# Branch B's gate path projected inside the gated MLP, and the second norm's shift on VectorE

## The diff under test

The eight tiles of z_b are no longer computed in a block ahead of z_c. They are spread over the steps of the gated MLP: one in step 4, one in step 6, two each in steps 7 and 8, one each in steps 9 and 10. The three places in a step are behind the input projections, behind the spatial mixing (sv), and behind the transposes (ocT). Their weights no longer use slot 0; they are loaded, once the convolution is done, into a part of the arena in which the scan later gathers its output (oacc). ScalarE does the SiLU of the tiles in the same steps. The shift of the second norm is added by VectorE right behind its scaling, with one xs buffer for two, and TensorE takes each block's transposes one block earlier. The weight loads of the second layer are no longer interleaved with GpSimd's adds.

```diff
+        zb_w = Region(arena, TOP, at_o + 8192).buf([8, 512], BF16)
...
+        zb_at = {4: (1, 0, 0), 6: (1, 0, 0), 7: (1, 1, 0), 8: (0, 1, 1), 9: (0, 0, 1), 10: (0, 1, 0)}
...
 # TensorE
             def norm_hT(tb):
-                w.wait_ge(*pool_norm.at("hb", tb))
+                w.wait_ge(*dve_norm.at("hb", tb))
...
             def c_mlp(l):
                             x.then_inc(*pe_c.up((name, l, t), ("used", l, name)))
+                    for j, hf in zb_tiles(t, 0):
+                        z_tile(l, "zb", pe_b, act_b, j, hf)
...
                         x.then_inc(*pe_c.up(("sv", l, tb)))
+                    for j, hf in zb_tiles(t, 1):
+                        z_tile(l, "zb", pe_b, act_b, j, hf)
...
                         x.then_inc(*pe_c.up(("ocT", l, tb), ("c_end", l)))
+                    for j, hf in zb_tiles(t, 2):
+                        z_tile(l, "zb", pe_b, act_b, j, hf)
...
             def gdn(l):
+                w.wait_ge(*act_b.at("z", l, "zb", 3, 1))
...
-                    if l == 0 and tb >= 3:
-                        norm_hT(tb - 3)
+                    if l == 0 and tb >= 2:
+                        norm_hT(tb - 2)
                 if l == 0:
-                    norm_hT(5)
                     silu_zT(1, "za", pe_a, act_a, (0,))
...
                 gab_proj(l)
-                silu_zT(l, "zb", pe_b, act_b)
                 silu_zT(l, "zc", pe_c, act_c)
...
 # ScalarE
             def c_mlp(l):
-                for tb in range(8):
+                for tb in range(8 + 3):
...
+                    if tb >= 8:
+                        zb_silu(l, tb)
+                        continue
...
+                    zb_silu(l, tb)
...
                 phase_a(l)
-                silu_zT(l, "zb", 4, act_b, pe_b)
                 decays(l)
...
 # VectorE
             def norm_xs(tb):
                 norm_root(1, tb)
+                stt(xs, x32[:, tb, :], stat[:, 8 + tb:9 + tb], g_row, ALU.mult, ALU.mult).then_inc(*dve_norm.up(("xs", tb)))
+                w.wait_ge(*dve_norm.now())
                 if tb >= 2:
-                    w.wait_ge(*pool_norm.at("hb", tb - 2))
-                stt(xs[tb % 2], x32[:, tb, :], stat[:, 8 + tb:9 + tb], g_row, ALU.mult, ALU.mult).then_inc(*dve_norm.up(("xs", tb)))
+                    w.wait_ge(*pe_norm.at("hT", tb - 2))
+                tt(hb[tb % 2], xs, s_row, ALU.add).then_inc(*dve_norm.up(("hb", tb)))
...
 # GpSimd
+                w.wait_ge(*pe_b.at("pc", l, 23))
+                pool.dma_start(out=zb_w, in_=w_in[l][:, O_ZB:O_ZB + 512].rearrange("(k p) c -> p k c", p=128)).then_inc(*d_zb.up(("zb", l)))
                 first = [g_decay(l, 0, d) for d in range(2)]
...
-                pool.tensor_tensor(out=hb[tb % 2], in0=xs[tb % 2], in1=s_row, op=ALU.add).then_inc(*pool_norm.up(("hb", tb)))
```

More of the change, by code:

```diff
@@ L138, in emit @@
             signal("dve_" + s) for s in ("mod", "norm", "a", "attn", "b", "c", "gdn", "merge"))
-        pool_a, pool_gdn, pool_b, pool_c, pool_norm = (signal("pool_" + s) for s in ("a", "gdn", "b", "c", "norm"))
+        pool_a, pool_gdn, pool_b, pool_c = (signal("pool_" + s) for s in ("a", "gdn", "b", "c"))
         d_const, d_tab, d_row, d_rowp, d_y = (signal("d_" + s, 16) for s in ("const", "tab", "row", "rowp", "y"))
@@ L143, in emit @@
         d_wm = signal("d_wm", 16)
+        d_zb = signal("d_zb", 16)
         d_w = [signal("d_w%d" % i, 16) for i in range(4)]
@@ L345, in emit @@
         g_row, s_row = r.buf([1024]), r.buf([1024])
-        xs = [r.buf([1024]) for _ in range(2)]
+        xs = r.buf([1024])
         hb = [x[:, 512:1024].bitcast(BF16) for x in (scr, scr2)]
@@ L356, in emit @@
             WT["wkv", c] = (2 + c, 1, 1024, lambda l, c=c: w_ukv[l][c * 128:(c + 1) * 128])
-        WT["zb"] = (0, 8, 512, lambda l: w_in[l][:, O_ZB:O_ZB + 512])
         for k in range(3):
@@ L371, in emit @@
             WT["wo", hh] = ((0, 2)[hh], 8, 512, lambda l, hh=hh: w_o[l][:, hh * 512:(hh + 1) * 512])
+        zb_w = Region(arena, TOP, at_o + 8192).buf([8, 512], BF16)
         def wview(name):
+            if name == "zb":
+                return zb_w
             slot, kch, ncols, _ = WT[name]
@@ L378, in wland @@
         def wland(l, name):
+            if name == "zb":
+                return d_zb.at("zb", l)
             return (d_wkv[name[1]] if name[0] == "wkv" else d_w[WT[name][0]]).at("w", l, name)
@@ L389, in is_early, with zb_tiles @@
             return n == 0 and oc_ < 4
+        zb_at = {4: (1, 0, 0), 6: (1, 0, 0), 7: (1, 1, 0), 8: (0, 1, 1), 9: (0, 0, 1), 10: (0, 1, 0)}
+        def zb_tiles(t, place):
+            n = sum(sum(zb_at.get(i, (0, 0, 0))) for i in range(t)) + sum(zb_at.get(t, (0, 0, 0))[:place])
+            return [(i % 4, i // 4) for i in range(n, n + zb_at.get(t, (0, 0, 0))[place])]
         def cd(s_, d):
@@ L483, in norm_hT, with z_tile @@
                 x.then_inc(*pe_norm.up(("hT", tb)))
+            def z_tile(l, name, done, act, j, hf):
+                wz = wview(name)
+                ps = bank(MM, ("z", l, name, j, hf), act, ("z", l, name, j, hf))
+                w.wait_ge(*wland(l, name))
+                if l == 0:
+                    w.wait_ge(*dve_norm.at("hT", l, hf * 4 + 3))
+                w.wait_ge(*act_norm.at("hT", l, hf * 4 + 3))
+                for kc in range(8):
+                    i = pe.matmul(out=ps[:], lhsT=wz[:, kc, j * 128:(j + 1) * 128], rhs=hT[:, kc, hf * 512:(hf + 1) * 512],
+                                  start=(kc == 0), stop=(kc == 7))
+                i.then_inc(*done.up(("z", l, name, j, hf), ("used", l, name)))
             def silu_zT(l, name, done, act, halves_=(0, 1)):
-                wz = wview(name)
                 for hf in halves_:
                     for j in range(4):
[L489 to L497, removed]
+                        z_tile(l, name, done, act, j, hf)
             def a_F0(l, n):
@@ L1015, in norm1, with z_tile @@
                         norm_hT(t - 2)
+            def z_tile(l, name, br0, done, pe_, j, hf):
+                w.wait_ge(*pe_.at("z", l, name, j, hf))
+                act.activation(out=brT[:, br0 + j, hf * 512:(hf + 1) * 512], in_=MM.tile("z", l, name, j, hf)[:],
+                               func=AF.Silu).then_inc(*done.up(("z", l, name, j, hf)))
             def silu_zT(l, name, br0, done, pe_):
@@ L1019, in silu_zT @@
                     for j in range(4):
-                        w.wait_ge(*pe_.at("z", l, name, j, hf))
-                        act.activation(out=brT[:, br0 + j, hf * 512:(hf + 1) * 512], in_=MM.tile("z", l, name, j, hf)[:],
-                                       func=AF.Silu).then_inc(*done.up(("z", l, name, j, hf)))
+                        z_tile(l, name, br0, done, pe_, j, hf)
             def a_sqq(l, n):
@@ L1183, in c_mlp, with zb_silu @@
                     act.activation(out=gv[tb % 2], in_=MM.tile("cv", l, tb)[:], func=AF.Gelu_apprx_tanh).then_inc(*act_c.up(("cv", l, tb)))
+                    zb_silu(l, tb)
+            def zb_silu(l, t):
+                for place in range(3):
+                    for j, hf in zb_tiles(t, place):
+                        z_tile(l, "zb", 4, act_b, pe_b, j, hf)
             def decays(l):
@@ L1899, in user @@
                 k = name if isinstance(name, str) else name[0]
-                return {"mod": pe_mod, "za": pe_a, "wA0": pe_a, "wA1": pe_a, "wuq": pe_a, "zb": pe_b, "qkv": pe_b,
+                return {"mod": pe_mod, "za": pe_a, "wA0": pe_a, "wA1": pe_a, "wuq": pe_a, "qkv": pe_b,
                         "zc": pe_c, "cu": pe_c, "cv": pe_c, "br": pe_merge, "gl": pe_merge, "wo": pe_merge}[k]
@@ L2058, in pool_program @@
             for l in range(2):
[L2059 to L2069, removed]
+                for name in ("za", "wA0", "wA1", "wuq", ("wkv", 0), ("wkv", 1)):
                     load(l, name)
@@ L2083, in pool_program @@
                     load_half(1, 0, None)
-                    load(l, "zb")
                     for k in range(1, 8):
```

## What the kernel has to compute

```python
h = _rms(x, norm_g) * (1 + scale) + shift
(cq, ckv, krope, z_a, qkv_b, ga, gb, z_b, cu, cv, z_c, gl) = split(h @ w_in)
o_a = attention(cq, ckv, krope)                    # branch A
o_b = _rms(delta_net(silu(conv(qkv_b)), ga, gb))   # branch B, forward and backward scan
u, v = gelu(cu), layer_norm(gelu(cv))              # branch C, gated MLP in chunks of 128 positions
o_c = u * (einsum('gpq,bnqgc->bnpgc', w_s, v) + b_s)
br = stack([o_a * silu(z_a), o_b * silu(z_b), o_c * silu(z_c)])
y = sum(sigmoid(gl) * (br @ w_branch)) @ w_o
x = x + gate * y
```

## Where the time went without the edit

| | before |
|---|---|
| time, median of 3 runs | 1449.55 us (1448.47 to 1450.01) |
| the profiled execution: its own time, span | 1450.66 us, 1449.1 us |
| PE (TensorE) busy | 1267.7 us (87%) |
| DVE (VectorE) busy | 865.7 us (60%) |
| ACT (ScalarE) busy | 697.9 us (48%) |
| POOL (GpSimd) busy | 414.1 us (29%) |
| the chain that ended last | PE 67%, DVE 11%, issue 7%, ACT 7%, DMA 4%, POOL 2% |

### Profiler output for the unedited kernel

How to read it: one execution, slowest core, us unless ns; L and a number is a source line. 1 busy time by engine, 2 the same in 40 slices (tenths; PEclk the granted TensorE clock), 3 DMA queues, 4 the chain that set the end, 5 groups by cost and what they waited for, 6 DMA issues and landing times.

```text
span 1449.1 us, 34951 instructions; the slowest of 8 cores (1441.6 to 1449.1 us)
## 1 busy us (share of the span) xinstructions
PE 1267.7 (87%) x13032; PEld 789.0 (54%) x13116; DVE 865.7 (60%) x1534; ACT 697.9 (48%) x1350; POOL 414.1 (29%) x520
## 2 busy tenths in 40 slices
PE   3777899988799988999967879999887999889998
PEld 3444344565478877544433534346645878764443
DVE  1458588353855566545593859954455656663557
ACT  2469887545244443322234879955443444432220
POOL 1134111152545443200033530004344454421000
PEclk9899899999899999999988979999999999999999
DMA  9913666161000004566415234023400000155452
GB/s 189 198 34 46 74 73 88 20 88 16 15 3 17 18 3 74 89 101 87 56 20 84 55 39 69 1 33 45 60 1 16 17 4 18 33 87 77 70 87 117
DMA packets 83028, 80.59 MB, mean 56 GB/s; under 512 B 7856, under 2 KB 75568, under 8 KB 82864
## 3 DMA queue, kind: packets, MB, share of 16 engines
q0 software_dynamic: 62656, 58.04, 29.1%
q1 hardware_dynamic: 20208, 20.31, 4.6%
HBM read 125.62 MB, written 10.75 MB: 94 GB/s over the span
## 4 chain that ended last, share of the span: by engine, by line
PE 67%; DVE 11%; issue 7%; ACT 7%; DMA 4%; POOL 2%; SPq 0%; DVEq 0%; ACTq 0%; POOLq 0%
PE pp L913 9%; PE pp L818 5%; PE pp L495 5%; PE pp L824 5%; PE pp L904 4%; PE pp L592 4%; PE ps L629 3%; DMA x<-xin 3%; PE ps L913 3%; DVE arena L1325 3%; DVE arena L1333 2%; PE pp L680 2%; PE pp L662 2%; DVE scr L1543 2%; PE pp L505 2%
## 5 line engine op out<-in xcount | busy, mean ns | idle before, releaser
L1138 ACT ACTIVATE arena<-pp 128x1024 bf16<-128x1024 f32 x160 | 161.6, 1023 | 23.6 <-PE pp L592 17.1
L913 PE MATMUL pp<-hT,wr 128*128 128x512 bf16 x580 | 138.6, 379 | 0.6
L1325 DVE TENSOR_TENSOR arena<-pp,arena 128x512 f32<-128x512 f32 (+2 forms) x121 | 79.0, 653 | 90.0 <-ACT arena L1287 83.2
L1543 DVE RECIPROCAL scr<-ps 64x512 f32<-64x512 f32 x32 | 107.4, 3355 | 32.1 <-PE ps L629 31.6
L1287 ACT ACTIVATE arena<-pp 128x512 f32<-128x512 f32 x74 | 44.2, 597 | 150.3 <-PE pp L913 146.6
L592 PE MATMUL pp<-arena 100*128 100x512 bf16 x320 | 99.3, 394 | 9.3 <-ACT arena L1138 3.4
L1336 DVE TENSOR_REDUCE arena<-scr 128x8 f32<-128x768 f32 (+2 forms) x68 | 49.2, 743 | 79.0 <-ACT scr L1165 75.9
L629 PE MATMUL ps<-arena 128*128 128x512 bf16 x308 | 94.3, 386 | 1.6 <-issue 0.4
L913 PEld LDWEIGHTS pp<-hT,wr 128*128 128x128 bf16 x592 | 57.8, 98 | 69.4
L1895 POOL DMA_DIRECT2D wr<-w_in x32 | 28.8, 903 | 200.6 <-PE pp L904 94.9
L495 PE MATMUL pp<-hT,wr 128*128 128x512 bf16 x303 | 72.2, 394 | 6.2 <-ACT hT L1006 4.5
(11 more groups left out here) (364 smaller groups left out, 3113.6 us busy)
## 6 DMA issues: line engine op xcount, KB each, us to landing
wr<-w_in POOLq DMA_DIRECT2D x28, 1024.0 KB, 11.9
wm<-w_mod POOLq DMA_DIRECT2D x16, 512.0 KB, 7.5
wr<-w_br POOLq DMA_DIRECT2D x6, 1024.0 KB, 12.4
wr<-w_mod POOLq DMA_DIRECT2D x4, 1024.0 KB, 25.9
x<-xin SPq DMA_DIRECT2D x8, 512.0 KB, 27.4
wr<-w_o POOLq DMA_DIRECT2D x4, 1024.0 KB, 12.5
y<-x SPq DMA_DIRECT2D x8, 512.0 KB, 2.6
nckv<-arena SPq DMA_DIRECT2D x16, 128.0 KB, 1.7
```

Source lines behind the costliest of these rows:

```text
L913: x = pe.matmul(out=gl[:], lhsT=wgp[:, kc, (oc_ % 4) * 128:(oc_ % 4 + 1) * 128], rhs=hT[:, kc, hf * 512:(hf + 1) * 512], start=(kc == 0), ...
L1138: act.activation(out=PT[idx % 3], in_=SP2.tile("S", l, idx)[:], func=AF.Exp, scale=SC).then_inc(*act_attn.up(("PT", l, idx)))
L1325: return dve.tensor_tensor(out=out, in0=in0, in1=in1, op=op)
L1543: dve.reciprocal(out=rden[own], in_=po[ones]).then_inc(*dve_attn.up())
```

## Forecast, written ahead of the run

TensorE was taken to bound the gate block, VectorE the MLP tail's waits and the change of layers. From 1449.55 us, 2 x (13.3 - 5.5) = 15.6 and 3.9 us were subtracted, giving 1430 us, range 1421 to 1441.

## On the chip

The kernel now needs 1.5% less time.

The changed kernel takes 1427.05 us (median of 4 runs, 1426.86 to 1429.66) against 1449.01 us for the kernel before on the same chip: ratio 0.9849, 95% interval [0.9835, 0.9863], 22 us less. The profiled execution took 1427.04 us, its slowest core 1425.4 us. Executions in which the cores of one die ran at a lower granted clock than the rest, and took longer, are left out here and in all that follows.

A forecast was written before the change was run, and what follows sets the result against it.

The forecast's parts named there:

- 13.3 us a layer goes from the gate stage: Between attention and branch C's projection: removing eight gapless TensorE tiles, 13.8 us, takes 13.3 us a layer off the chain.
- The half microsecond that stays: Gate stage: about 0.5 us a layer remains, as ScalarE's decay arithmetic loses its cover and holds up the next banks.
- about +5.5 us a layer in the gated MLP: Gated MLP: the returning tiles add about 3 us ahead and 3 us behind the last input projection, less 0.5 for clock.
- The piece behind the last input projection: Gated MLP tail: six tiles and seven short groups need about 13.5 us where the tail took 10.5, another 3 us.
- the two tiles ahead of it: Gated MLP: two tiles push back the last input projection by nearly their full length, about 3 us.
- keeps a higher clock, perhaps 0.5 us a layer: Gated MLP tail: once filled, it should keep a higher clock than 0.70, returning perhaps 0.5 us.
- VectorE's pace at the change of layers: Change of layers: 1.7 us goes, an add of about 1.3 comes; 0.4 us a block, 2.8 by the seventh.
- The handoff to TensorE behind it: Change of layers: the handoff behind VectorE's seventh block shortens by 1.1 us, within about 3.9 us gained.
- ScalarE's table loads delay the MLP: Gated MLP: table loads and all eight tiles delay it in full, 13.8 + 5.1 us, giving 1457 us; slower got 0.06.

## Afterwards

### Why the prediction was right

The main cause: the eight tiles of branch B's gate path, 13.8 us of TensorE a layer, went from a stage where TensorE had no gap to one where it waited for VectorE, and there they cost only 4.6 and 4.1 us: in the first layer TensorE's waits for VectorE in that stage fell from 11.2 to 2.5 us (slowest cores), and its mean granted clock rose from 0.89-0.94 to 0.97-1.00. With the tiles moved and the norm's shift left on GpSimd the kernel took 1431.62 us against 1448.22 us, about 17 of the 22 us; with the norm changed and the tiles left in place it took 1445.08 us, 3 us less. With the same tiles in one block behind the gated MLP, everything else as in the change, that stage took 66.9 and 67.9 us in place of 54.7 and 55.0, and the kernel 1455.14 and 1456.16 us in place of 1427.05. The forecast was 1430 us, the measured time 1427.05, a gain of 22 us in place of 19.5. Point by point:

- Forecast: 13.3 us a layer goes from the gate stage. Measured 13.1 and 13.3 us. The half microsecond that stays is there: SiLU waits for the decay arithmetic and a 1.28 us table load, and TensorE stands still for it once.
- Forecast: about +5.5 us a layer in the gated MLP. Measured +4.6 and +4.1 us. The term was too large by 0.9 and 1.4 us. The piece behind the last input projection, with six of the tiles, was right: on the slowest cores it went from 10.0 us (383.67 to 393.63) to 13.1 us (371.15 to 384.20), forecast 10.5 to 13.5, and on every core it grew by 3.1 us. The mis-sized piece is the two tiles ahead of it. They were charged at nearly full length, 3 us, since TensorE was busy 7.71 of 8 us just ahead of the last input projection. The first of the two stands earlier, where TensorE was busy 7.12 of 8 us (368 to 376 us of the kernel before). That piece grew from 39.2 to 41.6 us on the slowest cores, and by 1.6 and 1.0 us on the median core of the two layers. With both tiles moved behind the last input projection the stage became longer by 1.0 and 2.2 us: short waits for VectorE of up to 1.5 us stand between the projections, and the early tiles fill them.
- Forecast: filled, the stretch behind the last input projection keeps a higher clock, perhaps 0.5 us a layer. The effect is there and larger. It shows behind the stage: from the scan's first transposes to its first full-width matmul took 393.63 to 398.14 us, 4.5 us, before, and 384.20 to 387.80 us, 3.6 us, after. All eight cores show these 0.9 us in both layers; with the tiles moved and the norm left as it was this stretch takes 3.6 us too, and with the norm changed and the tiles left in place 4.5. Scan and merge as a whole are shorter by 1.0 and 0.8 us; such whole stages vary by more than this from run to run (with the tiles moved alone 0.2 us shorter and 1.7 longer).
- Forecast: VectorE's pace at the change of layers goes from 6.2 to 5.8 us a block, and 3.9 us are gained. The pace came out as forecast, 6.22 to 5.85 us, from the parts forecast: VectorE's add of x fell from 2.39 to 0.69 us once GpSimd no longer added beside it, and the shift cost VectorE 1.23 us. The handoff to TensorE behind it shortened from 2.7 to 1.55 us, 1.1 us as forecast. The stage gained 5.5 us on the median core, also with the norm changed alone (57.6 to 52.1 us). What was missed is the clock: before, TensorE idled for 5.6 us ahead of the next gate tiles and did them with a granted clock of 0.58 around their start; four tiles took 8.1 us on the slowest core (760.35 to 768.40) and 6.9 us after. Over the whole stage the mean granted clock was 0.88 to 0.91 before and is 1.00 after, on all eight cores. The terms of VectorE's pace stood, the term for TensorE's clock was left out.
- Forecast as possible, but not expected: ScalarE's table loads delay the MLP and turn the change into 1457 us. They do not: each load takes 1.28 us of ScalarE while TensorE works. In the first gated MLP TensorE waited for ScalarE 1.0 us in both kernels, and in the changed one 0.7 us more ahead of the scan. With four loads a layer fewer, as the two early tiles were placed later, the MLP did not shorten.
- Not forecast: the second layer's projections and attention took 167.0 us in place of 164.6. The code there is the same, and the time goes with the granted clock: on every core of the six traces this stage took 164.4 to 164.9 us with a mean granted clock of 0.97, or 166.2 to 168.3 us with 0.93 to 0.96. Two of the eight cores were in the longer group in the kernel before, six in the changed kernel, eight with the norm changed alone, four with the tiles moved alone, five with all tiles in a block behind the gated MLP, and two again with the two early tiles placed later, where the code up to this stage is that of the changed kernel. So these 2.4 us are not shown to belong to the change, and what puts a core into one group or the other is left open.

That the forecast time is near the measured one is partly luck, as errors cancel: the two gated MLPs, the two stages behind them and the change of layers each came out better than forecast, by 2.3, 1.8 and 1.6 us, and 3.1 us were lost where nothing was forecast (2.4 us in the stage just named, 0.7 us in the second half of z_a).

### What to carry to other kernels

Independent matmuls are cheapest where another engine sets the pace: look for a stage in which TensorE waits often and briefly, and put them between the links of that chain, one or two at each place. The same work as one block at the end of the stage cost all of its time and more (16.5 us for 13.8), and its first matmuls ran at the clock that had fallen during the waits. And when work is moved between VectorE and GpSimd, count what the two do to each other: taking an add from GpSimd cost VectorE 1.23 us and gave it back 1.70.

### What the runs showed of the hardware

- A VectorE add of 128x512 with both inputs in SBUF took 2.39 us beside a GpSimd add of 2.34 us and 0.69 us otherwise; a VectorE multiplication with one input in PSUM, which GpSimd's add overlapped at its end, took 0.68 us in both kernels.
- After waits that left TensorE busy for 2.91 of 9 us the granted clock was 0.60, so 1.2 in place of 2.4 GHz for most of that stretch. The block of matmuls behind it took about 1.7 us more than at full clock.
- A change of ScalarE's function cost 1.28 us, with 0.34 us of idle time before the load.
- The projections and attention of the second layer, the same code in every kernel here, took 164.4 to 164.9 us on cores with a mean granted clock of 0.97 and 166.2 to 168.3 us on cores with 0.93 to 0.96, within single executions.
